# Expert tokens of a mixture-of-experts loop: fetched as rows by an indirect DMA and transposed, in place of a gather by selection matmuls

## The edit

The modulated latent tokens, `hxtok`, are also written to a DRAM tensor `hx_rows` (1 MB, four DMAs issued by ACT). In every turn but the last, PE multiplies the next turn's `pick` by a column `tokc` of token numbers, which gives the token number of each slot; DVE casts it to an integer index; GpSimd starts an indirect DMA that fetches 128 rows of 4 KB (0.5 MB) into `xg`; and PE transposes `xg` (8 transposes of 128x128) behind down unit 6. The gather by 16 matmuls is left for the first turn only. The split by ACT and DVE follows down unit 9's split. `tokc` is made by four DVE instructions ahead of the routing, and the buffers `yp`, `sqf`, `ssf`, `rsf` move by 1024 elements to make room for `xg`.

```diff
         ss16 = put("ss16", [P, 16])
         nitems = put("nitems", [1, 2], i32)
         scrap = put("scrap", [1, 1])
+        tokc = put("tokc", [P, LTB])
+        slot_tok = put("slot_tok", [P, 1], mybir.dt.uint32)
+        hx_rows = nc.dram_tensor("hx_rows", (LAT, D), f32).ap()
 
         hH = put("hH", [P, KT, TOK], f32r)
         hL = put("hL", [P, KT, TOK], f32r)
...
 
         hlat = u("hlat", 0, [P, KT, LAT], region=l_at)
         hxtok = u("hxtok", 0, [P, LTB, D])
+        xg = u("xg", 0, [P, D], region=l_at)
         lg8 = u("lg8", KT * LAT, [NE, LAT], region=l_at)
         hTe = [u(f"hTe{x}", 2048 + 1024 * i, [P, KT, P], f32r) for i, x in enumerate("HL")]
         sil = u("sil", LTB * D, [P, NCOL], region=h_at)
...
         rt = u("rt", 7008, [P, 160])
         actT = [u(f"actT{x}", 7168 + 2816 * i, [P, NHT, P], f32r) for i, x in enumerate("HL")]
         outsb = u("outsb", 0, [P, LTB, D], region=h_at)
-        yp = u("yp", 0, [P, D], region=l_at)
-        sqf = u("sqf", 1024, [P, D], region=l_at)
-        ssf = u("ssf", 2048, [P, LTB], region=l_at)
-        rsf = u("rsf", 2056, [P, LTB], region=l_at)
+        yp = u("yp", 1024, [P, D], region=l_at)
+        sqf = u("sqf", 2048, [P, D], region=l_at)
+        ssf = u("ssf", 3072, [P, LTB], region=l_at)
+        rsf = u("rsf", 3080, [P, LTB], region=l_at)
 
         def xt_tokens(b, half):
 
...
         route_ready = sem("route_ready")
         pick_ready = sem("pick_ready")
         gather_mm = sem("gather_mm")
+        hx_stored = sem("hx_stored")
+        idx_ready = sem("idx_ready")
+        xg_in = sem("xg_in")
+        tok_ready = sem("tok_ready")
         hteh_ready = sem("hteh_ready")
         hte_ready = sem("hte_ready")
         gu_mm = sem("gu_mm")
...
                     last = tp(bank[2 + b % 2][:, i * P:(i + 1) * P], act[:, b % 2, i * P:(i + 1) * P], ident)
                 last.then_inc(act_tp, 1)
 
-            def slots(item):
+            def slots(item, last_turn):
 
                 pe.wait_ge(here_ready, item + 1)
                 for b in range(LTB):
                     tp(bank[1][:, b * P:(b + 1) * P], here[:, b, :], ident)
+                if not last_turn:
+                    pe.wait_ge(pick_ready, item + 2)
+                    for b in range(LTB):
+                        mm(bank[1][:, 258:259], pick[:, b, :], tokc[:, b:b + 1], start=b == 0, stop=b == LTB - 1)
                 for b in range(LTB):
                     last = mm(bank[1][:, 256:257], here[:, b, :], gcur[:, b:b + 1], start=b == 0, stop=b == LTB - 1)
                 last.then_inc(spread_tp, 1)
...
                     last = mm(o, hTe[0][:, k, :], w[:, i, :], start=False, stop=k == KT - 1)
                 last.then_inc(gu_mm, 1)
 
+            pe.wait_ge(tok_ready, 1)
             pe.wait_ge(pick_ready, 1)
             for half in range(2):
                 pe.wait_ge(hxtok_ready, 2 * half + 2)
...
                     if b == 0:
                         pe.wait_ge(xacc_ready, 2 * item + 2)
                         scatter(1)
-                if not last_turn:
-                    pe.wait_ge(pick_ready, item + 2)
-                    pe.wait_ge(xacc_ready, 2 * item + 3)
-                    for half in range(2):
-                        gather(half)
                 for n in range(DN):
                     w = expert_high(item, 2 * GU + n)
                     pe.wait_ge(actT_ready, item * NB + ((2 * n + 1) // 4 + 3))
...
                     last.then_inc(down_mm, 1)
                     if n == 1:
                         transposes(item, WIDE)
-                        slots(item)
+                        slots(item, last_turn)
+                    if n == 6 and not last_turn:
+                        pe.wait_ge(xacc_ready, 2 * item + 3)
+                        pe.wait_ge(xg_in, 16 * item + 16)
+                        for half in range(2):
+                            for j in range(4):
+                                k = 4 * half + j
+                                last = tp(bank[6 + half][:, j * P:(j + 1) * P], xg[:, k * P:(k + 1) * P], ident)
+                            last.then_inc(gather_mm, 1)
             with pe.Fori(0, final) as item:
                 turn(item, False)
             turn(final, True)
...
                 scatter_part(bank[last_bank(half)][:, :], 0, half).then_inc(scatter_mm, 1)
             for half in range(2):
                 scatter_part(bank[last_bank(2 + half)][:, :], 1, half).then_inc(scatter_mm, 1)
+
+
+        @block.gpsimd
+        def _(gp):
+            gp.wait_ge(route_ready, 1)
+            final = gp.value_load(nitems[0:1, 1:2], min_val=NE - 1, max_val=2 * NE - 1)
+            gp.wait_ge(hx_stored, 16 * 4)
+            with gp.Fori(0, final) as item:
+                gp.wait_ge(idx_ready, item + 1)
+                gp.sem_inc(tok_ready, 1)
+                gp.indirect_dma_start(xg[:, :], None, hx_rows[:, :],
+                                      bass.IndirectOffsetOnAxis(ap=slot_tok[:, 0:1], axis=0)).then_inc(xg_in, 16)
 
 
         @block.scalar
...
                 sc.wait_ge(hxtok_tp, half + 1)
                 for b in range(LTB):
                     act_fn(hxtok[:, b, half * NCOL:(half + 1) * NCOL], bank[2 + 2 * b + half][:, :], ACT.Copy).then_inc(hxtok_ready, 1)
+            for half in range(2):
+                for b in range(LTB):
+                    sc.wait_ge(hxtok_ready, 2 * half + b + 1)
+                    cs = slice(half * NCOL, (half + 1) * NCOL)
+                    sc.dma_start(hx_rows[b * P:(b + 1) * P, cs], hxtok[:, b, cs]).then_inc(hx_stored, 16)
             high_to(SBASE + 2)
 
             sc.wait_ge(wdiff_ready, 1)
...
                         act_fn(sil[:, 0:w], bank[0][:, 0:w], ACT.Silu).then_inc(sil_ready, 1)
                         if b:
                             transposed(item, b - 1)
-                if not last_turn:
-                    for half in range(2):
-                        sc.wait_ge(gather_mm, 2 * item + half + 3)
-                        gathered(half)
                 for p in range(2 * GU + 2, EXP):
                     high(item, p)
                     if p == 2 * GU + 3:
                         transposed(item, WIDE)
+                    if p == 2 * GU + 9 and not last_turn:
+                        for half in range(2):
+                            sc.wait_ge(gather_mm, 2 * item + half + 3)
+                            gathered(half)
                 if not last_turn:
                     for p in range(2):
                         high(item, p, ahead=True)
...
             cnt = rt[:, 120:128]
             posn = rt[:, 128:144].rearrange("p (b e) -> p b e", b=LTB)
             mxc = rt[:, 144:145]
+            V.tensor_tensor(pick[:, 0, :], iota, ident, ALU.mult)
+            link(V.tensor_tensor(pick[:, 1, :], iota, ident, ALU.mult))
+            link(V.tensor_reduce(tokc[:, :], pick[:, :, :], AX.X, ALU.add))
+            V.tensor_scalar(tokc[:, 1:2], tokc[:, 1:2], float(P), None, ALU.add).then_inc(tok_ready, 1)
             link(V.tensor_scalar(desc, down_to, -1.0, float(NE), ALU.mult, ALU.add))
             dve.wait_ge(lg_tp, 1)
             link(V.tensor_tensor(lg, bank[1][:, 0:LTB * NE].rearrange("p (b e) -> p b e", b=LTB),
...
             dve.wait_ge(grow_ready, 2)
 
             def turn(item, last_turn):
+                dve.wait_ge(spread_tp, item + 1)
                 if not last_turn:
                     dve.wait_ge(gather_mm, 2 * item + 2)
                     build_pick(item + 1)
-                dve.wait_ge(spread_tp, item + 1)
                 for b in range(LTB):
                     V.tensor_scalar(gcur[:, b:b + 1], gatecol[:, b, bass.ds(item, 1)], 1.0, None, ALU.mult)
                     last = V.tensor_scalar(here[:, b, :], iota, slotpos[:, b, bass.ds(item, 1)], None, ALU.is_equal)
...
                         transposed_low(item, b - 1)
                     if step == GU - 1:
                         hidden(item, b, bank[0][:, 256:512])
-                if not last_turn:
-                    for half in range(2):
-                        gathered_low(item + 1, half)
                 for p in range(2 * GU + 2, EXP):
                     low(item, p)
+                    if p == 2 * GU + 9 and not last_turn:
+                        for half in range(2):
+                            gathered_low(item + 1, half)
                     if p == 2 * GU + 3:
                         dve.wait_ge(spread_tp, item + 2)
+                        if not last_turn:
+                            V.tensor_copy(slot_tok[:, :], bank[1][:, 258:259]).then_inc(idx_ready, 1)
                         V.tensor_copy(gslot[:, :], bank[1][:, 256:257])
                         V.tensor_copy(spread[:, :], bank[1][:, 0:256]).then_inc(spread_ready, 1)
                         transposed_low(item, WIDE)
```

## What the kernel has to compute

```python
D_MODEL, SEQ, CTX_LEN, DEPTH = 1024, 256, 256, 2
FFN_HIDDEN, N_EXPERTS, TOP_K, EPS = 2816, 8, 2, 1e-6

def rmsnorm(x, g):
    return x * lax.rsqrt(jnp.mean(x * x, axis=-1, keepdims=True) + EPS) * g

def modulate(h, shift, scale):
    return h * (1 + scale) + shift

def swiglu(h, w_gate_up, w_down):
    gt, up = jnp.split(h @ w_gate_up, 2, axis=-1)
    return (jax.nn.silu(gt) * up) @ w_down

def moe_swiglu(h, w_router, b_router, w_gate_up, w_down):
    logits = (h @ w_router).astype(jnp.float32) + b_router.astype(jnp.float32)
    top_v, top_i = lax.top_k(logits, TOP_K)
    top_w = jax.nn.softmax(top_v, axis=-1)
    gates = jnp.sum(jax.nn.one_hot(top_i, N_EXPERTS, dtype=jnp.float32) * top_w[..., None], axis=-2).astype(h.dtype)
    y = jnp.zeros_like(h)
    for e in range(N_EXPERTS):
        y = y + gates[..., e:e + 1] * swiglu(h, w_gate_up[e], w_down[e])
    return y

# layer 0: mixer (mLSTM, Fourier, convolution) and dense SwiGLU on context and latent tokens
# layer 1: the same mixer, then for the 256 latent tokens:
hx = modulate(rmsnorm(x, norm2_g[layer]), sh2, sc2)
x = x + g2 * moe_swiglu(hx, w_router, b_router, w_gate_up, w_down)
return rmsnorm(x, final_norm_g)
```

## Where the time went without the edit

| | |
|---|---|
| time, median of 3 executions | 1736.54 us (1736.14 to 1739.67) |
| the profiled execution | 1734.12 us, span 1732.2 us |
| PE busy | 1668.1 us (96%) |
| DVE busy | 1150.5 us (66%) |
| ACT busy | 906.4 us (52%) |
| GpSimd (POOL) busy | 0.2 us (0%) |
| mean granted TensorE clock | 0.987 |
| HBM read, written | 397.69 MB, 1.05 MB |

### Profiler output for the unedited kernel

The page is one execution under the profiler, slowest core; times in us unless marked ns, Lnnn a source line. Parts: engine busy times, 40 slices in busy tenths (PEclk is TensorE's granted clock), DMA queues, the critical chain, the costliest instruction groups (busy, mean ns, idle before and its releaser), DMA issues.

```text
span 1732.2 us, 22044 instructions
## 1 busy us (share of the span) xinstructions
PE 1668.1 (96%) x8407; PEld 1339.3 (77%) x8407; DVE 1150.5 (66%) x1250; ACT 906.4 (52%) x885; POOL 0.2 (0%) x4
## 2 busy tenths in 40 slices
PE   5999999999999999798989999999999999999998
PEld 2688658988888887688578888888888888888886
DVE  3784455622223333793458889898988989898887
ACT  3523533422222223634347677676767767676775
POOL 0000000000000000000000000000000000000000
PEclk9999999999999999899999999999999999999999
DMA  9526483333322223143837989797998979799894
GB/s 352 165 85 218 146 307 109 96 97 98 97 98 91 81 84 97 49 147 121 312 126 254 336 303 388 283 383 290 387 370 301 388 285 383 289 388 369 302 388 165
DMA packets 212966, 399.64 MB, mean 231 GB/s; under 512 B 8064, under 2 KB 80040, under 8 KB 212904
## 3 DMA queue, kind: packets, MB, share of 16 engines
q1 hardware_dynamic: 212464, 398.61, 64.5%
q10 hardware_dynamic: 440, 0.15, 0.0%
HBM read 397.69 MB, written 1.05 MB: 230 GB/s over the span
## 4 chain that ended last, share of the span: by engine, by line
PE 92%; DVE 3%; ACT 2%; DMA 1%; issue 1%; ACTq 0%; DVEq 0%
PE bank L1024 19%; PE bank L598 12%; PE bank L599 12%; PE bank L600 12%; PE bank L1077 10%; PE bank L1028 9%; PE bank L1083 5%; PE bank L623 2%; PE bank L752 2%; PE bank L973 1%; PE bank L735 1%; PE bank L998 1%; DMA raw<-in_w_in_dram 1%; PE bank L979 1%; DVE wL L1483 1%
## 5 line engine op out<-in xcount | busy, mean ns | idle before, releaser
L1939 DVE TENSOR_TENSOR wL<-raw,wH 128x2048 fp32r<-128x2048 f32 x262 | 594.1, 2287 | 85.8 <-ACT wH L1406 85.5
L1406 ACT ACTIVATE wH<-raw 128x2048 fp32r<-128x2048 f32 x262 | 500.5, 1917 | 149.8 <-PE bank L1028 77.2
L1024 PE MATMUL bank<-wH,hTeH 128*128 128x512 f32 x704 | 281.2, 399 | 0.5 <-DVE hTeL L1898 0.5
L1024 PE MATMUL bank<-wH,hTeL 128*128 128x512 f32 x704 | 278.1, 395 | 0.0
L1483 DVE TENSOR_TENSOR wL<-raw,wH 128x2048 fp32r<-128x2048 f32 (+1 forms) x67 | 151.1, 2257 | 189.8 <-ACT wH L1129 189.6
L598 PE MATMUL bank<-hH,wH 128*128 128x512 f32 (+1 forms) x624 | 232.9, 373 | 15.9 <-DVE wL L1483 8.9
L599 PE MATMUL bank<-hL,wH 128*128 128x512 f32 (+1 forms) x624 | 231.8, 371 | 0.0
L600 PE MATMUL bank<-hH,wL 128*128 128x512 f32 (+1 forms) x624 | 231.7, 371 | 0.0
L1129 ACT ACTIVATE wH<-raw 128x2048 fp32r<-128x2048 f32 (+1 forms) x67 | 126.2, 1883 | 139.8 <-PE bank L600 127.7
L1028 PE MATMUL bank<-wL,hTeH 128*128 128x512 f32 x704 | 193.0, 396 | 0.0
L1028 PEld LDWEIGHTS bank<-wL,hTeH 128*128 128x128 f32 x704 | 132.2, 188 | 32.1 <-DVE wL L1939 0.2
(11 more groups left out here) (253 smaller groups left out, 2089.8 us busy)
## 6 DMA issues: line engine op xcount, KB each, us to landing
raw<-in_moe_w_gate_up_dram SPq DMA_DIRECT2D x160, 1024.0 KB
raw<-in_moe_w_down_dram SPq DMA_DIRECT2D x88, 1024.0 KB
raw<-in_w_mod_dram SPq DMA_DIRECT2D x48, 1024.0 KB
raw<-in_w_in_dram SPq DMA_DIRECT2D x22, 1024.0 KB
raw<-in_ffn_w_gate_up_dram SPq DMA_DIRECT2D x44, 512.0 KB
raw<-in_moe_w_gate_up_dram SPq DMA_DIRECT2D x32, 512.0 KB
raw<-in_ffn_w_down_dram SPq DMA_DIRECT2D x11, 1024.0 KB
raw<-in_w_out_dram SPq DMA_DIRECT2D x8, 1024.0 KB
```

Source lines behind the costliest of these rows:

```text
L1024: mm(o, hTe[m][:, k, :], w[:, i, :], start=k == 0 and m == 0, stop=False)
L1406: act_fn(wH[:, half, :], raw[:, n % RAW, :], ACT.Copy).then_inc(high_ready, 1)
L1939: V.tensor_tensor(wL[:, half, :], raw[:, n % RAW, :], f(wH[:, half, :]), ALU.subtract).then_inc(unit_ready, 1)
```

## Expected

PE was taken to bound the expert loop: 15.7 us won over 7 turns, less 0.8 us for DVE and up to 1 us for stores, about -14 us, gives 1722.5 us, range 1717 to 1734 us.

## Timing with the edit

Faster: a run takes 0.64% less time than it did.

The changed kernel takes 1726.66 us (median of 4 executions, 1724.35 to 1727.35) against 1738.11 us of the kernel before beside it (4 executions, 1736.14 to 1740.24): a ratio of 0.9936, 95% interval 0.9922 to 0.9950, so 11.1 us less (8.7 to 13.6 us).

What follows compares the result with a forecast made beforehand.

Steps and rivals of the forecast that it cites:

- the sum: Whole kernel: 15.7 us won in the loop, less the costs ahead of it, giving about -14 us.
- The transposes: Expert loop, each turn: eight new transposes on PE take 0.88 us, from four taking 0.44 us.
- the token-number matmuls: Expert loop, each turn: two one-column matmuls for slot numbers cost as much as the two for the gates, 0.37 us.
- 2.24 us a turn: Expert loop, PE: net saving per turn, the gather's 3.49 us less 0.88 and 0.37 us.
- 15.7: Expert loop: 7 turns at 2.24 us net each give 15.7 us less.
- the four DVE instructions that enter the routing: Routing chain ahead of the loop: estimated 0.3 us each, 0.8 us net added.
- The up to 1 us for them: Ahead of the loop: the stores on ACT add up to 1 us more.
- The strongest way to the other side: Expert loop: fetch queues behind weights, lands 19 us after index; PE waits 42 us, time about 1765 us; slower 0.14.
- The 1.5% of traffic: Expert loop: the fetch's added 0.5 MB a turn, 1.5% more traffic, fits into the DMA's idle share.

## Looking back

### Why the prediction was right, and what its sum left out

The prediction said 1722.5 us, 14 us less than before, because TensorE sets the time of the expert loop and the change takes work from it. The kernel takes 1726.66 us, 11.1 us less (8.7 to 13.6) by the ratio. The direction and the mechanism hold, the time lies in the range given (1717 to 1734), and the sum was some 3 us too large, for a term that it didn't have.

**The main cause, shown.** TensorE is busy for 100.00 of 100 us in the loop before and after. Each of seven turns loses a gather of 3.49 us and gains transposes of 0.79 us and token-number matmuls of 0.44 us, 2.26 us net, 15.8 us in all. With the gather of these turns replaced by transposes of 128 fixed rows and nothing else added (which leaves out the choice of tokens), 7 x (3.49 - 0.79) = 18.9 us were to go; the loop became 19.03 us shorter and the kernel went to 0.9899 of its time (0.9883 to 0.9914). With the gather only moved to the place of the transposes the loop took 807.51 us against 807.56. So the gain is TensorE's work taken out, and none that can be measured comes from the new place.

**The sizes of the steps.** The transposes were put at 0.88 us a turn and took 0.79; the token-number matmuls at 0.37 us and took 0.44. The two errors cancel: 2.24 us a turn forecast, 2.26 measured from the rows. With the two new small buffers put into free space, so that no other buffer of the loop's matmuls moved, the changed kernel's loop was 15.14 us shorter than before, where 15.7 had been forecast, and its time was 14.9 us less (12.5 to 17.4), where the whole sum had said 14. Most of what this loop lacks to the 15.8 us lies in its second turn, which is 0.6 us longer than the later ones; TensorE waits there 0.2 us for VectorE's `yL`.

**The step that was missing.** The prediction took it that the matmuls which stay keep their duration. They don't: the two new small buffers push all later ones up by 64 bytes, and from then on each matmul of the loop starts 234.0 ns behind the one before in place of 233.1 (means over some 3,180 neighbouring pairs), and a unit takes 2.812 us in place of 2.800. With nothing but the two unused buffers in the kernel before, the loop took 2.85 us more and the kernel 1.0026 of its time (1.0015 to 1.0036). With the change in full and these buffers put elsewhere a unit was back at 2.800 us, and the kernel at 0.9914 (0.9900 to 0.9928), against 0.9936 with them in the middle. Of the 15.1 us that the change saves in the loop it so gives back 2.5 (794.88 against 792.42 us). The rival to this was that the fetched rows or GpSimd's part slow TensorE. It fell: the slower unit is there in the turns before the first and behind the last fetch, and in a kernel that has none.

**The price ahead of the loop.** The prediction put 0.8 us on the four DVE instructions that enter the routing; the trace has 3.81 us in place of 3.12 from the logits' transposes to the position matmuls, 0.7 us. Moved behind the routing they gave 3.11 us there, but no change of the time that can be measured (a ratio to before of 0.9948, 0.9932 to 0.9964, against 0.9936, 0.9922 to 0.9950). The stores of 1 MB take ACT's queue until 911.5 us, and ACT begins the next weight unit 0.77 us later than its own work would let it; no wait of TensorE there is put down to it. The up to 1 us for them was not seen. In the changed kernel's profile the loop starts 5.1 us later than before; 2.6 us of that are already there ahead of the first changed instruction, and most of the rest is a first gather of 6.12 us in place of 3.84 at a granted clock that fell to its lower level of 1.2 GHz. That second part can be there without the change: of two other kernels that are the kernel before up to the loop, one took 6.46 us for the same gather and one 3.84. The first part is less clear. Some 2 of the 2.6 us arise between 719 and 744 us, where the granted clock is 0.51 from 738 to 741 us in the changed kernel and 1.00 before. In their one profile each, all four kernels with the moved buffers lose 0.6 to 3.4 us in this stretch against the kernel before, and the three others with the old places at most 0.1 us. The whole time leaves room for it too: the two unused buffers cost 4.5 us by the ratio (2.6 to 6.3) and 2.85 us in the loop. So the places may cost something ahead of the loop as well, by way of the clock; no run here shows that, or rules it out.

**The fetch.** The strongest way to the other side was that the rows land late, so that TensorE waits at the transposes. GpSimd starts the fetch 1 us behind the index (0.94 us for the instruction), and the rows land 6.6 us after that in the median and 8.1 us at most, while the DMAs of the core move 365 GB/s in all beside the first fetch and 410 beside the second. The transposes come 13.8 us behind the index (994.8 to 1008.6 us in the first turn), and TensorE never waited for them: it is never idle at the transposes in the trace. The 1.5% of traffic cost nothing either: with the fetch in full use and the buffers at their old places a unit took the same 2.800 us as in the kernel before, which has no fetch. The Trainium skill, DMA: Bandwidth & Descriptors, section SWDGE vs HWDGE vs iDMA, says that each DMA engine has 16 internal queues, that software and hardware descriptors feed different ones, and that it goes round them in turn. By that rule a fetch isn't held behind all queued weights, and the trace agrees: the rows were there 7.6 us behind the index, not 19.

**What stays open.** Why 64 bytes matter no run here shows, nor which of the moved buffers does it. In the loop's matmuls the stationary `hTe` and `actT` moved and the moving `wH` and `wL` did not; units of both kinds became slower. In the first layer's projection, stationary operands moved by the same 64 bytes and the matmuls became faster, 117.5 to 117.9 ns apart in place of 118.3, so it isn't that the later place is worse as such. The Trainium skill, SBUF — State Buffer, section Operand start alignment, says that an operand may start at any multiple of its element size and that this concerns what is legal, not speed. Both placements are legal by that, and here the speed differs by 0.4%. Of the 12.7 us that the loop gains in the two profiles, the medians show 11.45 (1738.11 less 1726.66); 0.7 of the difference is the four VectorE instructions ahead of the routing, and the rest is below what separates executions of one kernel (1736.14 to 1740.24 us before).

### What to carry to other kernels

Where one engine is busy without a gap, the gain of a change is the work taken off that engine times the turns (here the work cost the same at two places of the turn), and rows of that engine's timeline forecast it to within 1 us of 19 and 15; look first at whether the replacement can land in time, here 7.6 us needed and 13.8 available. Then compare the pitch of the instructions that did *not* change: some 3,000 matmuls at just under 1 ns each cost 2.5 us here, a sixth of what the loop had gained. New buffers are better put behind those that the inner loop reads, or into free space, so that a small allocation doesn't move every operand: the move may cost or gain, and only the pitch tells which.

### What the runs showed of the hardware that was not expected

- The pitch of back-to-back 128x512 matmuls depends on where their buffers lie in a partition: 233.1 ns with the stationary `hTe` and `actT` at a remainder of 32 bytes by 128, 234.0 ns at 96 bytes, at a granted clock of 1.00 in both, in four kernels of the first kind and four of the second. The sign isn't the same everywhere: for 128x256 matmuls with the stationary `hH` and `hL` at the same remainders it was 118.3 ns at 32 and 117.5 to 117.9 ns at 96. In the dense layer ahead, whose moving operands moved by the same 64 bytes, the mean was 233.3 ns at both, but with passes of 231, 232 and 237 ns at 96 where they were equal within 1 ns at 32.
- A float32 transpose of 128x128 takes TensorE 0.10 us (0.79 us for eight) and leaves one record; a float32 matmul of 128x128 takes 0.22 us (3.49 us for sixteen) and leaves two. Both figures are at a granted clock of 1.00.
- A one-column float32 matmul costs about as much as a 128-column one of the same kind: two take 0.37 to 0.44 us, while two of 128 columns take 0.44 us (an eighth of the 3.49 us for sixteen).
